# A gated MLP on one Trainium2 core: rows in pieces of 512, 512 and 64 instead of 384, 384 and 320

## The chip, the core and the metric

The kernel runs on one core of a Trainium2 chip. A core has a matrix engine (TensorE, here PE; its weight loads are listed apart, as PEld), three engines for elementwise work (VectorE or DVE, ScalarE or ACT, GpSimd or POOL), and SyncE (SP), which issues DMAs. Engines run their own instruction streams in order and wait for each other on semaphores. The metric is the device time of one execution in microseconds (us), the median over timed runs.

## The reference

One inference step of a one-layer decoder over 1024 prompt rows and 8 x 8 sample rows, 1088 rows in all with the same weights. The layer is a normalisation, one input projection split among three mixers (an RWKV-7 recurrence, latent attention, causal pooling), an output projection, and then the part that matters here, a gated MLP with a short causal convolution:

```python
def conv_ffn(xn, conv_prev, p):          # D_MODEL = 1024, D_FF = 2816, CONV_WIDTH = 3
    Bn, T, _ = xn.shape
    h = xn @ p['w_up']
    up, gate = h[..., :D_FF], h[..., D_FF:]
    gx = jnp.concatenate([conv_prev.astype(h.dtype), gate], axis=1)
    gc = p['conv_b'] + p['conv_w'][0] * gx[:, 0:T]
    for j in range(1, CONV_WIDTH):
        gc = gc + p['conv_w'][j] * gx[:, j:j + T]
    hh = jax.nn.silu(gc) * up
    return hh @ p['w_down'], gx[:, T:]
...
    yf, conv_new = conv_ffn(rmsnorm(x, p['g_ffn']), conv_prev, p)
    x = x + yf
```

The prompt rows begin with zero history; each of the 8 samples begins with its own two cached gate rows. All of it is float32.

## The kernel before

Activations are held transposed: features on the 128 partitions, the 1088 rows along the free dimension, prompt rows 0 to 1023 first and the 64 sample rows behind them. A matmul has a 128 x 128 block of weights as its stationary operand and streams some columns, which are rows of the model, through it; its output goes to one of eight PSUM banks of 512 float32 columns each (`PS[0]` to `PS[7]`, in the trace `bank`).

To keep float32 accuracy, every operand x is split into x_hi (rounded to float32r, a shorter float format) and x_lo = x - x_hi. The helper `product` (lines 198 to 202) issues three matmuls per block: w_hi x_hi, w_lo x_hi and w_hi x_lo. They are lines 200, 201 and 202 in every view. Each matmul has its own weight load.

`CH = [(0, 384), (384, 384), (768, 320)]` cuts the 1088 rows into three pieces. The third holds the last 256 prompt rows and the 64 sample rows. The input projection, the output projection and the MLP all loop over `CH`.

The MLP works through a list `stream` of items, one weight tile of 128 output features each: 22 "gate" items, 22 "up" items (8 blocks of 128 input features each, from `normed2T`) and 48 "down" items (8 for each of six groups of 4, 4, 4, 4, 3 and 3 gate/up pairs, with as many blocks as the group has pairs, from `inner`). The eight down items of a group stand right behind the first gate item of the next group; those of the last group stand at the end.

- SP fetches an item's weights into a ring of three raw buffers (`work` in the trace).
- ACT rounds them to `w_hi` (line 485), DVE subtracts to make `w_lo` (line 490), each two items ahead; the split weights have two buffers.
- PE waits for `w_lo` of its item, and before each piece for the bank that was used eight pieces earlier, and issues three matmuls per block (line 2611). Its order is item, then piece, then block.
- DVE takes the results out of the banks piece by piece: for a gate (`take_gate`, lines 2657 to 2671) it multiplies by the row's inverse norm `rstd` into a buffer laid out for the convolution, prompt columns and sample columns by instructions of their own; `conv` then makes six instructions over all rows. For an up item `inner` (2694 to 2707) multiplies piece by piece into `hraw`, and splits the product in `inner_hi` (ACT, line 2649) and `inner_lo` (line 2706). For a down item it adds to the residual (line 2721).
- ACT makes the tanh of the gate (line 2637). POOL copies the gate's history columns.

What sets the order on each engine is the order of `stream`: one loop per engine over the same list. The down items of a group wait, on PE, for `inner_lo` of the group's last pair.

Of the kernel before, what the change touches and what calls it, by code (L numbers as in the profile page):

```python
# [12 lines left out]
ALU = mybir.AluOpType  # L13
# [9 lines left out]
SEQ = 1024  # L23
NB = 8
TS = 8
NS = NB * TS
T = SEQ + NS
# [21 lines left out]
CH = [(0, 384), (384, 384), (768, 320)]  # L49
# [77 lines left out]
def build(nc, I, outs, upto="all"):  # L127
# [3 lines left out]
    with ctx:  # L131
# [26 lines left out]
        PS = [ctx.enter_context(nc.psum_tensor(f"bank{i}", [P, 512], F32)) for i in range(8)]  # L158
# [39 lines left out]
        def product(pe, out, w, x, first, last):  # L198

            pe.matmul(out, w[0], x[0], start=first, stop=False)  # L200
            pe.matmul(out, w[1], x[0], start=False, stop=False)  # L201
            return pe.matmul(out, w[0], x[1], start=False, stop=last)  # L202
# [76 lines left out]
        with nc.Block() as block:  # L279
# [30 lines left out]
            @block.sync  # L310
            def _(sp):
                for i in range(TT):
                    n = rows_of(i)
                    if i >= XS:
                        sp.wait_ge(t_raw, i - XS + 1)
                        sp.wait_ge(x_sc, i - XS + 1)
                    src = I["x_prompt"][0, i * P:(i + 1) * P, :] if i < TT - 1 else \
                        I["x_sample"].rearrange("b t d -> (b t) d")
                    sp.dma_start(xin[i % XS][0:n, :], src).then_inc(s_x[i % XS], 16)
                    if i == 0:  # L320
                        sp.dma_start(con[:, :], I["c_const"]).then_inc(s_const, 16)
                    if i >= 3:
                        spill_x(sp, i - 3)
                for i in range(2):
                    sp.dma_start(w_in_raw[i], I["w_in"][0].rearrange("(k p) c -> p k c", p=P)[:, :, i * P:(i + 1) * P]
                                 ).then_inc(w_in_sem[i], 16)
                for i in range(TT - 3, TT):
                    spill_x(sp, i)
# [2067 lines left out]
        rstd = sT_[:, R1:R1 + T]  # L2396
# [127 lines left out]

        GROUPS = [4, 4, 4, 4, 3, 3]
        G = max(GROUPS)
        first_of = [sum(GROUPS[:i]) for i in range(len(GROUPS) + 1)]
        stream = []  # L2530
        for gi, n in enumerate(GROUPS):
            for f in range(first_of[gi], first_of[gi] + n):
# [3 lines left out]
                stream.append(("up", f))  # L2536
        stream += [("down", len(GROUPS) - 1, m) for m in range(KD)]
        NW = len(stream)
# [23 lines left out]
        def rows_w(j):  # L2562
            return KD if stream[j][0] != "down" else GROUPS[stream[j][1]]

        def slot_of(f):
            gi = max(i for i in range(len(GROUPS)) if first_of[i] <= f)
            return f - first_of[gi]
# [6 lines left out]
        with nc.Block() as block:  # L2574
# [22 lines left out]
            @block.tensor  # L2597
            def _(pe):
                for j, item in enumerate(stream):
                    pe.wait_ge(w_lo, j + 1)  # L2600
                    if item[0] == "down":
                        pe.wait_ge(f_hl, first_of[item[1] + 1])
                    x = h2 if item[0] == "down" else xn2
                    for c, (t0, n) in enumerate(CH):
                        g = 3 * j + c
                        if g >= 8:
                            pj, pc = divmod(g - 8, 3)
                            done = {"gate": f_gate, "up": f_up, "down": f_dn}[stream[pj][0]]
                            pe.wait_ge(done, 3 * order[pj] + pc + 1)
                        for k in range(rows_w(j)):  # L2610
                            last = product(pe, PS[g % 8][:, 0:n], [w[:, k] for w in wsp[j % 2]],
                                           [v[:, k, t0:t0 + n] for v in x], k == 0, k == rows_w(j) - 1)
                        last.then_inc(f_mm, 1)
# [39 lines left out]
            @block.vector  # L2653
            def _(dve):
                link = chain(dve, f_steps)

                def take_gate(j, f):

                    if f >= 2:
                        dve.wait_ge(f_st, f - 1)  # L2660
                    p_seq, s_seq = seg(gring[f % 2], 2)
                    for c, (t0, n) in enumerate(CH):
                        g = 3 * j + c
                        dve.wait_ge(f_mm, g + 1)
                        k = min(n, SEQ - t0)
                        ins = dve.tensor_tensor(p_seq[:, t0:t0 + k], PS[g % 8][:, 0:k], rstd[:, t0:t0 + k], ALU.mult)  # L2666
                        if c == 2:
                            by_seq = [x.rearrange("p (b t) -> p b t", b=NB)
                                      for x in (PS[g % 8][:, k:k + NS], rstd[:, SEQ:T])]
                            ins = dve.tensor_tensor(s_seq[:, :, 2:], by_seq[0], by_seq[1], ALU.mult)  # L2670
                        ins.then_inc(f_gate, 1)

                def conv(f):
                    p_all = gring[f % 2][:, 0:2 + SEQ]
                    s_all = seg(gring[f % 2], 2)[1]
                    cv_s = cv[:, SEQ:T].rearrange("p (b t) -> p b t", b=NB)
                    dve.wait_ge(f_gate, 3 * f + 3)
                    dve.wait_ge(f_pre, f + 2)
                    for t in range(3):
                        w = vec("conv_w", t * FT + f)  # L2680
                        if t == 0:
                            dve.tensor_scalar(cv[:, 0:SEQ], p_all[:, 0:SEQ], w, vec("conv_b", f), ALU.mult, ALU.add)
                            link(dve.tensor_scalar(cv_s, s_all[:, :, 0:TS], w, vec("conv_b", f), ALU.mult, ALU.add))
                        else:
                            dve.scalar_tensor_tensor(out=cv[:, 0:SEQ], in0=p_all[:, t:t + SEQ], scalar=w,
                                                     in1=cv[:, 0:SEQ], op0=ALU.mult, op1=ALU.add)
                            ins = dve.scalar_tensor_tensor(out=cv_s, in0=s_all[:, :, t:t + TS], scalar=w, in1=cv_s,  # L2687
                                                           op0=ALU.mult, op1=ALU.add)
                            if t == 1:
                                link(ins)  # L2690
                            else:
                                ins.then_inc(f_conv, 1)

                def inner(j, f):
                    dve.wait_ge(f_tanh, f + 1)
                    link(dve.scalar_tensor_tensor(out=hraw, in0=hraw, scalar=1.0, in1=cv, op0=ALU.add,
                                                  op1=ALU.mult))
                    link(dve.tensor_tensor(hraw, hraw, rstd, ALU.mult))
                    for c, (t0, n) in enumerate(CH):
                        g = 3 * j + c  # L2700
                        dve.wait_ge(f_mm, g + 1)
                        dve.scalar_tensor_tensor(out=hraw[:, t0:t0 + n], in0=PS[g % 8][:, 0:n], scalar=0.5,
                                                 in1=hraw[:, t0:t0 + n], op0=ALU.mult, op1=ALU.mult
                                                 ).then_inc(f_up, 1)
                    dve.wait_ge(f_hh, f + 1)
                    dve.tensor_tensor(h2[1][:, slot_of(f)], hraw, h2[0][:, slot_of(f)].bitcast(F32), ALU.subtract
                                      ).then_inc(f_hl, 1)

                ffn_lo(dve, 0)
                ffn_lo(dve, 1)  # L2710
                for j, item in enumerate(stream):
                    if item[0] == "gate":
                        take_gate(j, item[1])
                        conv(item[1])
                    elif item[0] == "up":
                        inner(j, item[1])
                    else:
                        m = item[2]
                        for c, (t0, n) in enumerate(CH):
                            dve.wait_ge(f_mm, 3 * j + c + 1)  # L2720
                            dve.tensor_tensor(xT[:, m, t0:t0 + n], PS[(3 * j + c) % 8][:, 0:n], xT[:, m, t0:t0 + n],  # L2721
                                              ALU.add).then_inc(f_dn, 1)
                    if j + 2 < NW:
                        ffn_lo(dve, j + 2)
# [123 lines left out]
```

## Time and profile before

| | |
|---|---|
| timed runs (us) | 2148.63, 2153.54, 2152.48 |
| median (us) | 2152.48 |
| span of the profiled execution (us) | 2149.3 |
| time of the profiled execution around its span | not given apart |
| TensorE's mean granted clock | 0.948 of full speed |
| PE matmuls, busy share of the span | 93% |
| DVE, ACT, POOL, busy share | 50%, 28%, 15% |

The profile is one execution recorded by the hardware profiler. A line number is that of the kernel, and a helper's line collects all its callers, so the tile names tell stages apart: `normed2T` is read by gate and up items, `inner` by down items, `residualT` is written by down items. `128*128 128x384` is a matmul with a 128 x 128 stationary block and 384 columns. The durations of matmuls and weight loads reach from the first to the last of their work and overlap with their neighbours; the distance from start to start is the rate. Granted clock 1.00 is 2.4 GHz and 0.50 is 1.2 GHz.

### The profile page before, as it was taken

The page shows a single profiled execution, that of the slowest core. Times are in us where ns is not written, and L with a number is a line of the kernel's source. Part 1 is how long each engine was busy: PE and PEld are TensorE (multiplying, and loading weights), DVE is VectorE, ACT ScalarE, POOL GpSimd, SP SyncE. Part 2 cuts the span into 40 slices and gives each one's busy share as a digit, 9 for nine tenths or more (in the row PEclk, how much of TensorE's full clock was granted, in tenths as well). Part 3 has the DMA queues.
Part 4 walks back from the last instruction along what each step waited for, and adds up shares of the span by engine and source line. Part 5 has one row for each costly group of instructions (what it writes and reads, how often), then busy time and mean ns, then how long its engine had stood idle before and what let it go on. Part 6 is the DMA issues. An engine that isn't in the chain of part 4 may idle for free. (4 is left out here: it accounts for less than half of the span.)

```text
span 2149.3 us, 36383 instructions
## 1 busy us (share of the span) xinstructions
PE 1997.6 (93%) x13436; PEld 1752.8 (82%) x13436; DVE 1071.0 (50%) x2312; ACT 605.2 (28%) x1443; POOL 328.5 (15%) x651
## 2 busy tenths in 40 slices
PE   5999989989999659999999897999999999999997
PEld 5999965656666327989985597999999999999996
DVE  5333336754555485566543533553545545545555
ACT  5121224532323334545432432111111111111113
POOL 1000022334444034131310121000000000000000
PEclk8999999989999769999986798999999999999999
DMA  7111113025555100000003211112111121020202
GB/s 233 44 42 49 28 61 73 23 66 152 147 154 148 32 0 2 2 2 2 2 16 111 63 30 30 45 30 64 30 46 53 30 60 41 29 69 16 68 19 104
DMA packets 148250, 119.07 MB, mean 55 GB/s; under 512 B 22900, under 2 KB 136298, under 8 KB 147805
## 3 DMA queue, kind: packets, MB, share of 16 engines
q1 hardware_dynamic: 138189, 97.45, 15.5%
q0 software_dynamic: 9744, 18.78, 3.1%
q8 instruction: 110, 1.80, 0.3%
q14 instruction: 63, 0.52, 0.1%
q10 hardware_dynamic: 144, 0.52, 0.1%
HBM read 102.90 MB, written 11.44 MB: 53 GB/s over the span
## 5 line engine op out<-in xcount | busy, mean ns | idle before, releaser
L200 PE MATMUL bank<-normed2T_hi,w_hi 128*128 128x384 f32 (+1 forms) x1056 | 346.1, 328 | 4.3 <-DVE w_lo L490 4.3
L202 PE MATMUL bank<-normed2T_lo,w_hi 128*128 128x384 f32 (+1 forms) x1056 | 345.7, 327 | 0.0
L201 PE MATMUL bank<-normed2T_hi,w_lo 128*128 128x384 f32 (+1 forms) x1056 | 345.7, 327 | 0.0
L200 PEld LDWEIGHTS bank<-normed2T_hi,w_hi 128*128 128x128 f32 x1056 | 199.1, 189 | 5.5 <-DVE w_lo L490 5.5
L201 PEld LDWEIGHTS bank<-normed2T_hi,w_lo 128*128 128x128 f32 x1056 | 199.1, 189 | 0.0
L202 PEld LDWEIGHTS bank<-normed2T_lo,w_hi 128*128 128x128 f32 x1056 | 199.0, 188 | 0.0
L490 DVE TENSOR_TENSOR w_lo<-work,w_hi 128x1024 fp32r<-128x1024 f32 (+2 forms) x120 | 118.6, 990 | 131.4 <-ACT w_hi L485 130.2
L200 PE MATMUL bank<-inner_hi,w_hi 128*128 128x384 f32 (+1 forms) x528 | 174.5, 330 | 10.2 <-DVE w_lo L490 7.1
L202 PE MATMUL bank<-inner_lo,w_hi 128*128 128x384 f32 (+1 forms) x528 | 173.9, 329 | 0.0
L201 PE MATMUL bank<-inner_hi,w_lo 128*128 128x384 f32 (+1 forms) x528 | 173.7, 329 | 0.0
L200 PE MATMUL bank<-normedT_hi,w_hi 128*128 128x384 f32 (+3 forms) x480 | 158.0, 329 | 5.6 <-DVE w_lo L490 5.6
L485 ACT CAST w_hi<-work 128x1024 fp32r<-128x1024 f32 (+2 forms) x120 | 102.3, 858 | 214.9 <-PE bank L202 209.0
L201 PE MATMUL bank<-normedT_hi,w_lo 128*128 128x384 f32 (+3 forms) x480 | 157.8, 329 | 0.0
L202 PE MATMUL bank<-normedT_lo,w_hi 128*128 128x384 f32 (+3 forms) x480 | 157.7, 328 | 0.0
L2721 DVE TENSOR_TENSOR residualT<-bank,residualT 128x384 f32<-128x384 f32 x144 | 76.1, 534 | 128.0 <-PE bank L202 127.9
L2627 POOL COPY rwkv_streamsT<-work 128x2 f32<-128x2 f32 x22 | 4.1, 186 | 728.0 <-DVE work L2670 728.0
L2637 ACT ACTIVATE rwkv_streamsT<-rwkv_streamsT 128x1088 f32<-128x1088 f32 x22 | 24.5, 1114 | 313.8 <-DVE rwkv_streamsT L2687 313.8
L2666 DVE TENSOR_TENSOR work<-bank,rwkv_streamsT 128x384 f32<-128x384 f32 (+1 forms) x66 | 33.9, 513 | 154.5 <-PE bank L202 152.3
L200 PEld LDWEIGHTS bank<-inner_hi,w_hi 128*128 128x128 f32 x528 | 99.5, 189 | 11.7 <-DVE w_lo L490 8.4
L201 PEld LDWEIGHTS bank<-inner_hi,w_lo 128*128 128x128 f32 x528 | 99.7, 189 | 0.0
L202 PEld LDWEIGHTS bank<-inner_lo,w_hi 128*128 128x128 f32 x528 | 99.6, 189 | 0.0
L200 PEld LDWEIGHTS bank<-normedT_hi,w_hi 128*128 128x128 f32 (+1 forms) x480 | 90.3, 188 | 5.9 <-DVE w_lo L490 5.7
(473 smaller groups left out, 3954.8 us busy)
## 6 DMA issues: line engine op xcount, KB each, us to landing
work<-in_w_up_dram SPq DMA_DIRECT2D x44, 512.0 KB, 3.9
residualT<-in_cache_kv_latent_dram SPq DMA_DIRECT2D x80, 128.0 KB, 2.4
residualT<-in_cache_kv_latent_dram POOLq DMA_DIRECT2D x80, 128.0 KB, 2.6
work<-in_w_in_dram SPq DMA_DIRECT2D x19, 512.0 KB, 3.8
work<-in_w_down_dram SPq DMA_DIRECT2D x32, 256.0 KB, 2.9
weight_ring<-in_cache_kv_latent_dram POOLq DMA_DIRECT2D x48, 128.0 KB, 2.7
weight_ring<-in_cache_kv_latent_dram SPq DMA_DIRECT2D x48, 128.0 KB, 2.4
residualT<-residual_spill SPq DMA_DIRECT2D x1, 4352.0 KB, 16.7
```

The lines of the kernel that those rows point to most:

```text
L200: pe.matmul(out, w[0], x[0], start=first, stop=False)
L201: pe.matmul(out, w[1], x[0], start=False, stop=False)
L202: return pe.matmul(out, w[0], x[1], start=False, stop=last)
L485: act.copy(wsp[i % 2][0][:, 0:m[0], 0:m[1]], raw[:, 0:m[0], 0:m[1]]).then_inc(done, 1)
L490: dve.tensor_tensor(wsp[i % 2][1][:, 0:m[0], 0:m[1]], raw[:, 0:m[0], 0:m[1]], wsp[i % 2][0][:, 0:m[0], 0:m[1]].bitcast(F32), ALU.subtract) ...
L2627: nc.gpsimd.tensor_copy(gend[:, 0:2, f], p_seq[:, SEQ - 2:SEQ])
L2637: nc.scalar.activation(hraw, cv, ACT.Tanh, scale=0.5).then_inc(f_tanh, 1)
L2666: ins = dve.tensor_tensor(p_seq[:, t0:t0 + k], PS[g % 8][:, 0:k], rstd[:, t0:t0 + k], ALU.mult)
L2721: dve.tensor_tensor(xT[:, m, t0:t0 + n], PS[(3 * j + c) % 8][:, 0:n], xT[:, m, t0:t0 + n], ALU.add).then_inc(f_dn, 1)
```

## The change

The MLP alone gets a list of pieces of its own, `CF`, and its four loops go over it: PE's matmuls, and DVE's three ways of taking results. The input and the output projection stay with `CH`. In `take_gate` the third piece holds only sample rows, so the instruction for its prompt columns goes.

```diff
+        CF = [(0, 512), (512, 512), (1024, NS)]      # NS = 64
...
                     x = h2 if item[0] == "down" else xn2
-                    for c, (t0, n) in enumerate(CH):
+                    for c, (t0, n) in enumerate(CF):
                         g = 3 * j + c
...
                     p_seq, s_seq = seg(gring[f % 2], 2)
-                    for c, (t0, n) in enumerate(CH):
+                    for c, (t0, n) in enumerate(CF):
                         g = 3 * j + c
                         dve.wait_ge(f_mm, g + 1)
-                        k = min(n, SEQ - t0)
-                        ins = dve.tensor_tensor(p_seq[:, t0:t0 + k], PS[g % 8][:, 0:k], rstd[:, t0:t0 + k], ALU.mult)
-                        if c == 2:
+                        if c < 2:
+                            ins = dve.tensor_tensor(p_seq[:, t0:t0 + n], PS[g % 8][:, 0:n], rstd[:, t0:t0 + n],
+                                                    ALU.mult)
+                        else:
                             by_seq = [x.rearrange("p (b t) -> p b t", b=NB)
-                                      for x in (PS[g % 8][:, k:k + NS], rstd[:, SEQ:T])]
+                                      for x in (PS[g % 8][:, 0:NS], rstd[:, SEQ:T])]
                             ins = dve.tensor_tensor(s_seq[:, :, 2:], by_seq[0], by_seq[1], ALU.mult)
                         ins.then_inc(f_gate, 1)
```

In `inner` and for the down items (line 2719) the loop's list is replaced in the same way, and nothing else.

On PE, in the first gate item, where the second piece ends and the third begins, before:

```order
L200 MATMUL bank<-normed2T_hi,w_hi 128x384
L201 MATMUL bank<-normed2T_hi,w_lo 128x384
L202 MATMUL bank<-normed2T_lo,w_hi 128x384
L200 MATMUL bank<-normed2T_hi,w_hi 128x320
L201 MATMUL bank<-normed2T_hi,w_lo 128x320
L202 MATMUL bank<-normed2T_lo,w_hi 128x320
```

and in the changed kernel, at the same place:

```order
L200 MATMUL bank<-normed2T_hi,w_hi 128x512
L201 MATMUL bank<-normed2T_hi,w_lo 128x512
L202 MATMUL bank<-normed2T_lo,w_hi 128x512
L200 MATMUL bank<-normed2T_hi,w_hi 128x64
L201 MATMUL bank<-normed2T_hi,w_lo 128x64
L202 MATMUL bank<-normed2T_lo,w_hi 128x64
```

The matmuls are as many as before and stand in the same order; each piece's columns differ.

On DVE, the first gate item, from the two weight splits ahead of it to the convolution's first instructions (`work` is the gate buffer there, `rwkv_streamsT` holds `rstd` and the convolution's output), before:

```order
L490 TENSOR_TENSOR w_lo<-work,w_hi 128x1024 x2
L2666 TENSOR_TENSOR work<-bank,rwkv_streamsT 128x384 x2
L2666 TENSOR_TENSOR work<-bank,rwkv_streamsT 128x256
L2670 TENSOR_TENSOR work<-bank,rwkv_streamsT 128x8x8
L2682 TENSOR_SCALAR rwkv_streamsT<-work,small 128x1024
L2683 TENSOR_SCALAR rwkv_streamsT<-work,small 128x64
```

and in the changed kernel:

```order
L490 TENSOR_TENSOR w_lo<-work,w_hi 128x1024 x2
L2667 TENSOR_TENSOR work<-bank,rwkv_streamsT 128x512 x2
L2672 TENSOR_TENSOR work<-bank,rwkv_streamsT 128x8x8
L2684 TENSOR_SCALAR rwkv_streamsT<-work,small 128x1024
L2685 TENSOR_SCALAR rwkv_streamsT<-work,small 128x64
```

The eviction of 256 prompt columns is gone from the end of the item; the one of 8 x 8 sample columns alone stands between the last matmul and the convolution.

## Rows read from the trace of the kernel before

**Rows 1.** The page: busy time of an engine; TensorE's granted clock in 40 slices.
```profile
PE 1997.6 (93%) x13436; PEld 1752.8 (82%) x13436; DVE 1071.0 (50%) x2312; ACT 605.2 (28%) x1443; POOL 328.5 (15%) x651
...
PEclk8999999989999769999986798999999999999999
```

**Rows 2.** Windows in the MLP: length, busy us per engine (instructions), PEclk, DMA share, GB/s.
```profile
1500.00:1600.00 100.00, 98.83 (x600) 98.57 (x600) 52.36 (x77) 15.25 (x17) 4.29 (x12) 1.00 0.12 35
1600.00:1700.00 100.00, 100.00 (x609) 100.00 (x608) 49.17 (x70) 14.21 (x15) 3.22 (x9) 1.00 0.17 48
```

**Rows 3.** PE groups by shape: xcount | busy us, mean ns | idle before, releasers.
```profile
L200 PE MATMUL bank<-normed2T_hi,w_hi 128*128 128x384 f32 x704 | 237.8, 338 | 4.3 <-DVE w_lo L490 4.3
...
L200 PE MATMUL bank<-normed2T_hi,w_hi 128*128 128x320 f32 x352 | 108.2, 307 | 0.0
...
L200 PE MATMUL bank<-inner_hi,w_hi 128*128 128x320 f32 x176 | 54.3, 308 | 0.0
...
L2172 PE MATMUL bank<-weight_ring,rwkv_streamsT 64*64 64x8 f32 x96 | 11.2, 252 | 0.0
```

**Rows 4.** Timeline of PE, one item's pieces: start us, us, instruction.
```profile
1401.11 0.34 PE L200 MATMUL bank<-normed2T_hi,w_hi 128*128 128x384 f32 x1
...
1405.27 0.31 PE L200 MATMUL bank<-normed2T_hi,w_hi 128*128 128x320 f32 x1
...
1408.78 0.34 PE L200 MATMUL bank<-normed2T_hi,w_hi 128*128 128x384 f32 x1
```

**Rows 5.** PEld groups by shape: 128, 96 and 64 columns of weights.
```profile
L200 PEld LDWEIGHTS bank<-normed2T_hi,w_hi 128*128 128x128 f32 x1056 | 199.1, 189 | 5.5 <-DVE w_lo L490 5.5
...
L200 PEld LDWEIGHTS bank<-normedT_hi,w_hi 128*96 128x96 f32 x24 | 3.9, 161 | 0.2
...
L1055 PEld LDWEIGHTS bank<-weight_ring,work 128*64 128x64 f32 x432 | 22.9, 136 | 12.3 <-issue 11.1 <-DVE weight_ring L942 0.5
```

**Rows 6.** Timeline of PE in the recurrence: plain float matmuls of 128 columns.
```profile
837.10 1.28 PE L1952 MATMUL bank<-work 128*128 128x128 f32 x10
838.22 0.39 PE L1952 MATMUL bank<-weight_ring 128*128 128x128 f32 x2
```

**Rows 7.** Timeline of PE in the samples' recurrence: matmuls of 8 columns.
```profile
1131.40 1.42 PE L2172 MATMUL bank<-weight_ring,rwkv_streamsT 64*64 64x8 f32 x12
```

**Rows 8.** Waits of PE, 1300 to 2095 us: waited, times, longest.
```profile
PE bank L200 <- DVE w_lo L490: 11.4, 6, 4.3
...
PE bank L200 <- issue: 3.1, 1, 3.1
```

**Rows 9.** Timeline of PE, first to second down item of two groups.
```profile
1438.29 0.31 PE L202 MATMUL bank<-inner_lo,w_hi 128*128 128x320 f32 x1
1439.76 0.44 PE L200 MATMUL bank<-inner_hi,w_hi 128*128 128x384 f32 x1 [1.17 <-DVE w_lo L490]
...
1989.11 0.31 PE L202 MATMUL bank<-inner_lo,w_hi 128*128 128x320 f32 x1
1991.84 0.44 PE L200 MATMUL bank<-inner_hi,w_hi 128*128 128x384 f32 x1 [2.42 <-DVE w_lo L490]
```

**Rows 10.** Timeline of DVE, a gate's last piece to `w_lo`; the last up piece.
```profile
1432.66 0.42 DVE L2666 TENSOR_TENSOR work<-bank,rwkv_streamsT 128x256 f32<-128x256 f32 x1 [2.96 <-PE bank L202]
1433.00 0.21 DVE L2670 TENSOR_TENSOR work<-bank,rwkv_streamsT 128x64 f32<-128x64 f32 x1
...
1439.01 0.69 DVE L490 TENSOR_TENSOR w_lo<-work,w_hi 128x512 fp32r<-128x512 f32 x1 [1.69 <-ACT w_hi L485]
...
2082.75 0.49 DVE L2702 SCALAR_TENSOR_TENSOR rwkv_streamsT<-bank,rwkv_streamsT 128x320 f32<-128x320 f32 x1 [1.45 <-PE bank L202]
```

**Rows 11.** Windows at both clocks: the recurrence, the samples, the last group's start.
```profile
845.00:860.00 15.00, 15.00 (x142) 12.51 (x141) 9.96 (x38) 6.18 (x19) 8.75 (x24) 1.00 0.01 3
1117.00:1168.00 51.00, 48.66 (x266) 34.13 (x264) 14.03 (x21) 7.02 (x18) 2.49 (x2) 0.50 0.07 17
...
2086.40:2089.80 3.40, 3.40 (x12) 3.40 (x12) 0.56 (x1) 0.00 (x0) 0.00 (x0) 0.50 0.20 58
```

More of the change, by code:

```diff
@@ L2698, in inner @@
                     link(dve.tensor_tensor(hraw, hraw, rstd, ALU.mult))
-                    for c, (t0, n) in enumerate(CH):
+                    for c, (t0, n) in enumerate(CF):
                         g = 3 * j + c
@@ L2718, in _ @@
                         m = item[2]
-                        for c, (t0, n) in enumerate(CH):
+                        for c, (t0, n) in enumerate(CF):
                             dve.wait_ge(f_mm, 3 * j + c + 1)
```

## The prediction

> **What bounds the kernel now.** I read the page first: TensorE (PE) is busy in 1997.6 of 2149.3 us and its clock digits are 9 almost everywhere in the second half of the span [rows 1]. Then busy time by windows: in two windows of the gated MLP, PE is busy 98.8 and 100 of 100 us, at clock 1.00, while VectorE (DVE) is busy half of the time [rows 2]. So the MLP is a chain of matmuls, and what it lasts is the number of matmuls times their spacing. The groups by shape give the number: the 320-column piece has 352 + 176 matmuls in each of the three lines of `product`, 1584 in all; the 384-column piece has twice as many [rows 3]. The mean of one there (338, 307 ns) is not the spacing, since matmuls overlap. The spacing comes from the timeline: 24 matmuls of the second 384-column piece start between 1401.11 and 1405.27, 24 of the 320-column piece between 1405.27 and 1408.78 [rows 4]. That is 4.16 / 24 = 173.3 ns and 3.51 / 24 = 146.3 ns. I call one matmul of each of the three pieces a triple: 2 x 173.3 + 146.3 = 492.9 ns, and 1584 x 492.9 ns = 781 us, nearly the whole stage.
>
> **The columns alone cost nothing.** From 320 to 384 columns the spacing grows by 27.1 ns, 0.423 ns a column, with 10.9 ns beside it. On that line 512 columns take 173.3 + 128 x 0.423 = 227.5 ns and 64 columns 146.3 - 256 x 0.423 = 37.9 ns. The triple would be 492.9 ns again: 1088 columns and three matmuls, before and after. For 512 columns I take the line, an estimate one step past its rows; its low end is 216.6 ns, if the 10.9 ns were not paid there, which is 2 x 10.9 x 1584 = 35 us less. Nothing in these rows speaks for more.
>
> **The weight load decides.** Every matmul has a weight load (PEld) of its own, 1056 of them in one line for 1056 matmuls, and it must fit under the matmul before it. Under 320 columns it does, since the spacing there is still on the line. Under 64 it needs a price of its own, and three rows bear on it. First, how long a load lasts depends on its columns: 189 ns with 128, 161 ns with 96, of the same kind of data, and 136 ns with 64 [rows 5]; that is 28 / 32 = 0.875 ns a column, so 128 columns stream in 112 ns and the rest of the 189 is latency. Second, plain float matmuls with 128 columns on both sides start 1.12 us / 10 = 112 ns apart, where load and matmul could each be the bound [rows 6]. Third, where a matmul has only 8 columns and cannot be the bound, matmuls with 64-column loads still start (1.42 - 0.25) / 11 = 106 ns apart, at half clock (the 0.25 us is one matmul) [rows 3, 7, 11]; at full clock and twice the columns that is 106 ns again. So 64-column matmuls should start 106 to 112 ns apart, and I take 112, which two of the rows give. Bounds from both sides: 37.9 ns, if the load is hidden after all, and 189 ns, if each load is waited for in full. Nothing below the columns' own line is possible unless the line itself breaks.
>
> The Trainium skill, "TensorE: Matmul & The Clock Gate", section "Back-to-back issue gap", has a rule that speaks against this price: at full clock the gap is the columns over 2.4 GHz plus 2.5 ns, and its table gives 1 to 64 columns about 60 cycles. By that rule, an estimate, a triple goes from 461 to 457 ns and the change would be worth -6 us. The trace departs from it already at 384 columns, with 173.3 ns measured where the rule has 162.5; no row of this trace shows it at 64 columns with 128-column loads.
>
> The sum of this part: 2 x 227.5 + 112 = 567.0 ns a triple, 74.1 ns more than now; 1584 x 74.1 ns = **117.4 us more**. These lie on the path in full, because PE has no idle time to give.
>
> **The stalls at a group's start shrink.** PE waits for `w_lo` 11.4 us in all and 3.1 us once for nothing shown [rows 8]. Four times this is the gap between the first and second down item of a group of four: the last start is at 1438.29, the next at 1439.76, 1.47 us instead of 0.15, so 1.33 us lost; once, in a group of three, it is 1989.11 to 1991.84, 2.58 us lost [rows 9]. The chain behind it runs on DVE from the end of the gate's last piece: evict 256 columns, evict the 64 sample columns, convolve, ScalarE's tanh and cast, then the DVE subtract that makes `w_lo` [rows 10]. The change works on both sides. The chain loses its 256-column eviction, 1433.00 - 1432.66 = 0.34 us. The first down item that PE has to work on meanwhile grows by 12 x 74.1 ns = 0.89 us (9 x 74.1 = 0.67 us in groups of three). So 1.23 of 1.33 us goes four times, 1.01 of 2.58 us once; the last wait, at the stage's end, hangs on the last up piece and loses about the difference between evicting 320 and 64 columns, 0.49 - 0.21 = 0.28 us. Together **6.2 us less**. What is late next there is the same `w_lo`, by 0.1 us and 1.6 us.
>
> **What I cost at nothing.** DVE evicts 512 + 512 + 64 columns instead of 384 + 384 + 320, one instruction fewer per gate; DVE is half idle [rows 2], and a bank is needed again only eight pieces later. If that cover went, PE would show waits for the lines 2667, 2704 and 2723 of the new kernel. No DMA, no ScalarE cast and no weight split changes in size or number, and no wait is added to any queue.
>
> **Sum.** +117.4 - 6.2 = +111.2 us. The profiled execution's span is 2149.3 us; what lies around it isn't given, but the three timed runs lie from 2148.6 to 2153.5 and their median, 2152.5, is 3.2 us above it. I add the difference to the median: **2263.7 us**, 5.2% slower. With 106 ns for the 64 columns it would be 9 us less. With 512 columns at 216.6 ns, 35 us less: 2229. With the 10.9 ns that the line carries beside the columns put on the load too (123 ns), 17 us more: 2281. So the likeliest case has a range of 2229 to 2281.
>
> **Rivals.**
> - *The load is hidden (not slower).* Place: the 64-column piece; price 37.9 ns a matmul, so triples don't change, and only the shorter eviction chain stays: 5 x 0.34 + 0.28 = 2.0 us off, **2150.5 us**. It decides if 64-column matmuls start less than about 40 ns apart. For it: PE takes loads ahead of matmuls, and everything in the MLP is on the column line today. Against it: [rows 5] and above all [rows 7], where nothing but the load can set 106 ns. 6 in 100.
> - *Load and matmul don't overlap.* Then 112 + 37.9 = 150 ns: 1584 x 112.1 = 177.6 us, less 6.9 us of stalls, **2323 us**. Against it: in [rows 7] two or more such terms don't fit into 106 ns. With 189 ns it would be 2384. 6 in 100.
> - *The clock falls.* In the 64-column piece the array streams a quarter of the time or so. Where matmuls of 8 columns ran for 51 us, PE was busy 48.7 us and the clock was 0.50 all the same; with 64 to 256 columns in the stretch 845 to 860 it was 1.00 [rows 11]. If each of the 44 gate and up items lost one stretch like that of 2086.4 to 2089.8 (3.4 us at 0.50, half of it lost), that is 44 x 1.7 = 75 us on top: **2338 us**. Against it: the piece lasts 24 x 112 ns = 2.7 us and is followed at once by 11 us of dense matmuls. 6 in 100.
>
> **How the numbers follow.** The forecast holds 82 in 100, the rivals 6 each. The range 2229 to 2325 takes the likeliest case's own range, what lies above it and the second rival, and leaves out the first and the third with a small tail of the forecast. A measurement of this kernel can tell about 0.2% (4.3 us) from no change. Only the first rival ends there, with a small part of it faster: faster 1, same 5, slower 94 in 100.
>
> **What would show it.** Right: 1584 matmuls of 128x64 that start 106 to 112 ns apart at clock 1.00, with 512-column ones 227 ns apart; gate and up items of 24 x 567 ns = 13.6 us instead of 11.8; PE's waits for `w_lo` near 5 us instead of 11.4. Wrong: a spacing near 38 or 150 ns, clock digits below 9 in the MLP, or new waits of PE for DVE's evictions. If the 512-column spacing is off the line, the size is wrong though the step is right.

## The result and the profile after

The changed kernel takes 2268.3 us (2265.6 to 2268.5, four runs) against 2152.1 us for the kernel before (2148.6 to 2153.5, four runs): 1.0539 times as long, with a 95% interval of 1.0524 to 1.0553, or +116.2 us where +111.2 was forecast. The span of the profiled execution is 2266.5 us, 117.2 us longer than before. The first and the last matmul of the MLP tell where these lie, before and then in the changed kernel:

```profile
1323.41 0.69 PE L200 MATMUL bank<-normed2T_hi,w_hi 128*128 128x384 f32 x1 [4.34 <-DVE w_lo L490]
...
2123.18 0.31 PE L202 MATMUL bank<-inner_lo,w_hi 128*128 128x320 f32 x1
```

```profile
1325.34 0.80 PE L200 MATMUL bank<-normed2T_hi,w_hi 128*128 128x512 f32 x1 [4.34 <-DVE w_lo L490]
...
2240.50 0.28 PE L202 MATMUL bank<-inner_lo,w_hi 128*128 128x64 f32 x1
```

The MLP went from 799.8 to 915.2 us, 115.4 more; another 1.9 us lies ahead of it, where the two kernels are the same.

In the middle of the MLP PE now has no idle time, but its weight loads do. Two windows of the MLP in the changed kernel, columns as in [rows 2]:

```profile
1500.00:1600.00 100.00, 100.00 (x521) 85.13 (x519) 47.69 (x60) 14.05 (x14) 3.13 (x9) 1.00 0.12 35
1600.00:1700.00 100.00, 100.00 (x530) 85.29 (x530) 37.01 (x58) 11.11 (x14) 1.94 (x6) 1.00 0.16 45
```

In 1600 to 1700 PE does 530 matmuls where it did 609, and the clock is 1.00 as before. A busy share of 100% is thus no sign that the array streams all the time: a matmul's record also covers its wait for its weights (0.28 us for 64 columns in the rows below, and 0.19 for the one whose weights were there). What it cost is seen in the start times. The timeline of PE over one item of the changed kernel (the second 512-column piece begins at 1401.75, the third piece at 1407.25, the next item at 1409.84, and that item's third piece and end at 1420.92 and 1423.52):

```profile
1401.75 0.39 PE L200 MATMUL bank<-normed2T_hi,w_hi 128*128 128x512 f32 x1
...
1407.02 0.39 PE L202 MATMUL bank<-normed2T_lo,w_hi 128*128 128x512 f32 x1
1407.25 0.19 PE L200 MATMUL bank<-normed2T_hi,w_hi 128*128 128x64 f32 x1
1407.28 0.28 PE L201 MATMUL bank<-normed2T_hi,w_lo 128*128 128x64 f32 x1
...
1409.29 0.28 PE L201 MATMUL bank<-normed2T_hi,w_lo 128*128 128x64 f32 x1
...
1409.84 0.48 PE L200 MATMUL bank<-normed2T_hi,w_hi 128*128 128x512 f32 x1
1410.16 0.39 PE L201 MATMUL bank<-normed2T_hi,w_lo 128*128 128x512 f32 x1
...
1420.92 0.19 PE L200 MATMUL bank<-normed2T_hi,w_hi 128*128 128x64 f32 x1
...
1423.52 0.48 PE L200 MATMUL bank<-normed2T_hi,w_hi 128*128 128x512 f32 x1
```

From 1407.28 to 1409.29 there are 18 steps between 64-column matmuls: 2.01 / 18 = 111.7 ns each, where 112 was forecast. From 1401.75 to 1407.25 there are 24 of 512 columns, 229.2 ns each, where the line through [rows 4] gave 227.5. The edges tell the mechanism: from the first 64-column matmul to the next start it is 0.03 us, and from the first 512-column matmul behind the piece 0.32 us. The loads below say why. The whole item lasts 1423.52 - 1409.84 = 13.68 us, 570.0 ns a triple, against 567.0 forecast and 492.9 before. That is a gate or up item. In the down items, a third of all triples, a triple went from 499 to 577 ns (the median item of four blocks from 5.99 to 6.92 us), so the difference is nearly the same.

The weight loads of the changed kernel by shape, to hold against [rows 5]:

```profile
L200 PEld LDWEIGHTS bank<-normed2T_hi,w_hi 128*128 128x128 f32 x1056 | 200.5, 190 | 34.7 <-DVE w_lo L490 5.5
L201 PEld LDWEIGHTS bank<-normed2T_hi,w_lo 128*128 128x128 f32 x1056 | 200.4, 190 | 28.3
```

One load lasts what it did, 190 ns. Their timeline at the start and at the end of the 64-column piece from 1407.25 to 1409.84:

```profile
1407.02 0.19 PEld L200 LDWEIGHTS bank<-normed2T_hi,w_hi 128*128 128x128 f32 x1
1407.25 0.19 PEld L201 LDWEIGHTS bank<-normed2T_hi,w_lo 128*128 128x128 f32 x1
1407.36 0.19 PEld L202 LDWEIGHTS bank<-normed2T_lo,w_hi 128*128 128x128 f32 x1
...
1409.82 0.19 PEld L200 LDWEIGHTS bank<-normed2T_hi,w_hi 128*128 128x128 f32 x1
1409.93 0.19 PEld L201 LDWEIGHTS bank<-normed2T_hi,w_lo 128*128 128x128 f32 x1
1410.16 0.19 PEld L202 LDWEIGHTS bank<-normed2T_lo,w_hi 128*128 128x128 f32 x1
```

Inside the piece they start 0.11 us apart, although the matmuls between them have only 64 columns to stream. The load of the first 64-column matmul (1407.25) starts at 1407.02, 0.23 us ahead of it, together with the last 512-column matmul, and is covered. The load of the first 512-column matmul behind the piece (1409.84) starts only at 1409.82, so that matmul has to wait for it.

PE's waits in the MLP of the changed kernel, as [rows 8] for the one before:

```profile
PE bank L200 <- DVE w_lo L490: 5.7, 2, 4.3
PE bank L200 <- issue: 2.8, 1, 2.8
```

The wait for `w_lo` fell from 11.4 to 5.7 us. Of its two occurrences the 4.3 us one is the start of the MLP and was there before; the other is the second down item of the group of three:

```profile
2088.11 0.28 PE L202 MATMUL bank<-inner_lo,w_hi 128*128 128x64 f32 x1
2089.78 0.50 PE L200 MATMUL bank<-inner_hi,w_hi 128*128 128x512 f32 x1 [1.40 <-DVE w_lo L490]
```

Instead of 2.73 us from start to start it is 1.67 [rows 9]; the four waits in groups of four are gone from the list.

### The profile page after: what moved, and what is told of

Read it like the earlier page. It is cut to its first block and busy times, and to the rows that moved or that the text cites. A ratio compares the mean times of both kernels' runs of the same rounds, so it can differ in the third digit from the quotient of the medians.

```text
span 2266.5 us, 36361 instructions
## 1 busy us (share of the span) xinstructions
PE 2122.0 (94%) x13436; PEld 1741.9 (77%) x13436; DVE 1071.5 (47%) x2290; ACT 605.6 (27%) x1443; POOL 327.4 (14%) x651
## 5 line engine op out<-in xcount | busy, mean ns | idle before, releaser
L200 PE MATMUL bank<-normed2T_hi,w_hi 128*128 128x512 f32 (+1 forms) x1056 | 375.3, 355 | 4.3 <-DVE w_lo L490 4.3
L201 PE MATMUL bank<-normed2T_hi,w_lo 128*128 128x512 f32 (+1 forms) x1056 | 373.9, 354 | 0.0
L202 PE MATMUL bank<-normed2T_lo,w_hi 128*128 128x512 f32 (+1 forms) x1056 | 371.9, 353 | 0.0
L200 PE MATMUL bank<-inner_hi,w_hi 128*128 128x512 f32 (+1 forms) x528 | 188.5, 357 | 4.2 <-issue 2.8
L201 PE MATMUL bank<-inner_hi,w_lo 128*128 128x512 f32 (+1 forms) x528 | 188.1, 356 | 0.0
L202 PE MATMUL bank<-inner_lo,w_hi 128*128 128x512 f32 (+1 forms) x528 | 187.0, 356 | 0.0
L2723 DVE TENSOR_TENSOR residualT<-bank,residualT 128x512 f32<-128x512 f32 x144 | 76.2, 535 | 152.7 <-PE bank L202 152.7
L201 PEld LDWEIGHTS bank<-inner_hi,w_lo 128*128 128x128 f32 x528 | 100.5, 190 | 15.7
L202 PEld LDWEIGHTS bank<-inner_lo,w_hi 128*128 128x128 f32 x528 | 100.4, 190 | 15.7
L2667 DVE TENSOR_TENSOR work<-bank,rwkv_streamsT 128x512 f32<-128x512 f32 x44 | 30.4, 692 | 152.7 <-PE bank L202 152.7
```

What stands on the lines that cost most here:

```text
L2667: ins = dve.tensor_tensor(p_seq[:, t0:t0 + n], PS[g % 8][:, 0:n], rstd[:, t0:t0 + n], ALU.mult)
```

## The experiments

Theory L: a matmul starts no sooner after the one ahead than its own weight load allows, 112 ns for 128 weight columns of these types, and a piece of few columns can't cover that. The rivals are named with each run. The kernel before was run beside each of them. The changed kernel was not, so a difference from its 2268.3 us compares two sessions; the kernel before took 2151.4 to 2152.6 us in them.

**A third piece of 128 columns.** At 64 columns a load of 112 ns and a stream at a quarter of the rate (107 ns) look alike. Twice the columns tell them apart.

```diff
+        CF = [(0, 512), (512, 448), (960, 128)]     # kernel before, CF in the MLP's four loops
```

> The pieces are 512, 448 and 128 columns (64 prompt and the 64 sample rows in the third). Theory L (a float32r matmul can't start before its own 128-column weight load, about 112 ns after the last one): 128-column matmuls stand 112 ns apart like 64-column ones, a triple is 231 + 200 + 112 = 543 ns against 493 before and 570 with 64 columns, so 1584 x 50 ns = +80 us less about 6 us of stalls: 2226 us. Rival N (narrow float32r matmuls stream their columns at a quarter of the rate, which at 64 columns is also 107 ns): 128-column matmuls stand 213 ns apart or more, a triple is 644 ns, and the time is about 2380 us.

Measured: 2224.3 us, 1.0339 times the kernel before (1.0324 to 1.0355). In the timeline of the third piece, 18 steps lie between these rows:

```profile
1400.10 0.27 PE L201 MATMUL bank<-normed2T_hi,w_lo 128*128 128x128 f32 x1
...
1402.11 0.27 PE L201 MATMUL bank<-normed2T_hi,w_lo 128*128 128x128 f32 x1
```

That is 111.7 ns again, for twice the columns. The narrow piece has a floor, not a rate. Rival N's 2380 us is out.

**Half the weight columns.** The same 64-column piece with loads half as wide.

```diff
-                            last = product(pe, PS[g % 8][:, 0:n], [w[:, k] for w in wsp[j % 2]],
+                            m = P if c < 2 else P // 2
+                            last = product(pe, PS[g % 8][0:m, 0:n], [w[:, k, 0:m] for w in wsp[j % 2]],
```

> As the changed kernel, but the 64-column piece uses only the first 64 of the 128 weight columns, so its loads are half as wide, and the sample rows of half the features are left out in the MLP. Streamed columns and the number of matmuls and loads stay. Theory L: 64-column matmuls stand 53 to 58 ns apart instead of 112, a triple is 52 to 57 ns shorter, 1584 x that is 82 to 90 us: 2178 to 2186 us. Rival N (the slow streaming of narrow matmuls is the bound): spacing stays 107 to 112 ns and the time at 2268 us.

Measured: 2191.4 us, 1.0188 (1.0173 to 1.0204), 76.9 us less than the changed kernel's 2268.3. The loads by shape, and then the timeline of the 64-column matmuls with 18 steps between the rows:

```profile
L200 PEld LDWEIGHTS bank<-normed2T_hi,w_hi 128*64 128x64 f32 x352 | 48.4, 138 | 1.9
```

```profile
1408.61 0.22 PE L201 MATMUL bank<-normed2T_hi,w_lo 128*64 128x64 f32 x1
...
1409.66 0.22 PE L201 MATMUL bank<-normed2T_hi,w_lo 128*64 128x64 f32 x1
...
1409.95 0.48 PE L200 MATMUL bank<-normed2T_hi,w_hi 128*128 128x512 f32 x1
...
1422.39 0.48 PE L200 MATMUL bank<-normed2T_hi,w_hi 128*128 128x512 f32 x1
```

The load's record falls from 190 to 138 ns, by 52, and the matmuls stand 1.05 / 18 = 58.3 ns apart instead of 111.7, by 53. Columns streamed and instructions are the same, so the weight columns set the spacing. The edit also halves the rows that a narrow matmul writes, so by itself it doesn't tell the load from the output. The load rows of the changed kernel do: the wait stands ahead of a matmul, where its load is, and not behind it. The time is 5 us above the upper end expected: the spacing came out at the expectation's upper end, and with shorter down items the waits at a group's start came back. PE's waits in the MLP of this kernel:

```profile
PE bank L200 <- DVE w_lo L490: 8.1, 6, 4.3
```

An item lasts 1422.39 - 1409.95 = 12.44 us, 518.3 ns a triple, 51.7 less than in the changed kernel: 1584 x 51.7 ns = 81.9 us less, and with 2.4 us more of waits 79.5 us less. The medians gave 76.9, which the intervals allow (0.15% each way), and the profiled spans 80.0 (2266.5 and 2186.5).

**The narrow piece between wide matmuls.** If loads could run several matmuls ahead, the time that a 512-column matmul leaves over would cover its narrow neighbours.

```diff
-                    for c, (t0, n) in enumerate(CF):
-                        ...                          # wait for the bank of piece c
-                        for k in range(rows_w(j)):
-                            last = product(...)
-                        last.then_inc(f_mm, 1)
+                    for cs in ((0,), (1, 2)):
+                        ...                          # wait for the banks of all c in cs
+                        for k in range(rows_w(j)):
+                            for c in cs:
+                                last = product(...)
+                                if k == rows_w(j) - 1:
+                                    last.then_inc(f_mm, 1)
```

> As the changed kernel, but the second 512-column piece and the 64-column piece are interleaved by weight block: three matmuls of 512 columns, then three of 64. Theory L with one load ahead of the running matmul: nothing is gained, since the load behind a 64-column matmul still has only that matmul to hide under; 2268 us, up to 5 us more because both pieces are now evicted at the item's end. Rival Q (loads run several matmuls ahead): per block six loads of 112 ns are 672 ns and fit under 3 x 231 + 3 x 38 = 807 ns, a triple falls to about 500 ns, and the time to about 2155 us.

Measured: 2274.7 us, 1.0563 (1.0547 to 1.0579), 6.4 us more than the changed kernel and 1.4 more than the 5 us allowed for, though the two intervals overlap. One weight block of the interleaved pieces on PE's timeline:

```profile
1404.56 0.48 PE L200 MATMUL bank<-normed2T_hi,w_hi 128*128 128x512 f32 x1
1404.88 0.40 PE L201 MATMUL bank<-normed2T_hi,w_lo 128*128 128x512 f32 x1
1405.11 0.39 PE L202 MATMUL bank<-normed2T_lo,w_hi 128*128 128x512 f32 x1
1405.34 0.19 PE L200 MATMUL bank<-normed2T_hi,w_hi 128*128 128x64 f32 x1
1405.37 0.28 PE L201 MATMUL bank<-normed2T_hi,w_lo 128*128 128x64 f32 x1
1405.48 0.28 PE L202 MATMUL bank<-normed2T_lo,w_hi 128*128 128x64 f32 x1
1405.59 0.48 PE L200 MATMUL bank<-normed2T_hi,w_hi 128*128 128x512 f32 x1
```

The block lasts 1.03 us, 343 ns for one matmul of each width, against 229.2 + 111.7 = 340.9 in the changed kernel; rival Q's 807 / 3 = 269 is out. The first narrow one has its load covered (0.03 us), and the first wide one behind pays it (0.32 us). So only one load is done ahead of the running matmul, and this order doesn't help. Gate and up items take 13.76 us instead of 13.68, 3.5 us in 44 of them, and the waits for `w_lo` are 7.0 us instead of 5.7; what is left of the 6.4 is within the noise.

**A third piece of 256 columns.** This asks where the floor ends: 256 columns need 119 ns on the column line.

```diff
+        CF = [(0, 448), (448, 384), (832, 256)]     # kernel before, CF in the MLP's four loops
```

> The pieces are 448, 384 and 256 columns (192 prompt and the 64 sample rows in the third), all else as in the kernel before. Theory L: a matmul lasts the longer of its columns' time (10.9 ns + 0.423 ns a column) and the load's 112 ns; 256 columns need 119 ns and lie above it, so a triple is 200 + 173 + 119 = 492 ns and the time stays at 2151 to 2154 us. Rival F: the fixed 10.9 ns comes on top of the load (123 ns for 256 columns), 1584 x 4 ns = 6 us more, 2158 us.

Measured: 2150.7 us, 1.0000 (0.9991 to 1.0009). On PE's timeline, 9 steps of the 448-column piece and 18 of the third piece:

```profile
1399.04 0.36 PE L201 MATMUL bank<-normed2T_hi,w_lo 128*128 128x448 f32 x1
...
1400.84 0.36 PE L201 MATMUL bank<-normed2T_hi,w_lo 128*128 128x448 f32 x1
...
1405.51 0.28 PE L201 MATMUL bank<-normed2T_hi,w_lo 128*128 128x256 f32 x1
...
1407.63 0.28 PE L201 MATMUL bank<-normed2T_hi,w_lo 128*128 128x256 f32 x1
```

With 256 columns it is 117.8 ns, on the line and not on top of the load, and with 448 it is 200.0. That rules out rival F. It also shows that this cut is free: 448, 384, 256 costs what 384, 384, 320 does.

**The weight split ahead of the convolution.** This tests the stall term by itself, in the kernel before with its own pieces.

```diff
 # ACT
                     if item[0] == "gate":
+                        if j + 2 < NW:
+                            ffn_hi(act, j + 2)
                         gate(j, item[1])
+                        continue
 # DVE
                         take_gate(j, item[1])
+                        if j + 2 < NW:
+                            ffn_lo(dve, j + 2)
                         conv(item[1])
+                        continue
```

> The kernel before with its pieces of 384, 384 and 320; in a gate item ACT rounds the weights of the item after next before its tanh and DVE makes their low part right behind the gate's eviction, ahead of the convolution. It tests the stall term alone. If the wait at a group's start hangs on the convolution that stands ahead of that split, four waits of 1.33 us and one of 2.58 us go: 7.9 us less, 2144 us, and PE's wait for w_lo falls from 11.4 to about 4 us. Rival: the convolution is only pushed behind, and the up item or the next down items wait in its place; 2150 to 2154 us.

Measured: 2139.5 us, 0.9940 (0.9927 to 0.9954): 13.1 us less than the kernel before, and less than the changed one. DVE's timeline from the gate's last piece on, to hold against [rows 10]:

```profile
1431.29 0.43 DVE L2669 TENSOR_TENSOR work<-bank,rwkv_streamsT 128x256 f32<-128x256 f32 x1 [2.96 <-PE bank L202]
1431.63 0.21 DVE L2673 TENSOR_TENSOR work<-bank,rwkv_streamsT 128x64 f32<-128x64 f32 x1
1432.00 0.69 DVE L490 TENSOR_TENSOR w_lo<-work,w_hi 128x512 fp32r<-128x512 f32 x1 [0.15 <-ACT w_hi L485]
1432.61 0.82 DVE L2685 TENSOR_SCALAR rwkv_streamsT<-work,small 128x1024 f32<-128x1024 f32 x1
```

The split starts 0.71 us after the start of the 256-column eviction instead of 6.35. PE's waits for it in the MLP of this kernel:

```profile
PE bank L200 <- DVE w_lo L490: 4.3, 1, 4.3
```

All five waits inside the stage are gone, 7.9 us from start to start. The gain is larger than the 7.9 us expected; its interval is 9.9 to 15.7 us, and the profiled spans differ by 11.4 (2149.3 and 2137.9). The traces tell where these 11.4 lie. The MLP's first and last matmul in this kernel:

```profile
1322.43 0.69 PE L200 MATMUL bank<-normed2T_hi,w_hi 128*128 128x384 f32 x1 [4.34 <-DVE w_lo L490]
...
2111.85 0.31 PE L202 MATMUL bank<-inner_lo,w_hi 128*128 128x320 f32 x1
```

That is 789.4 us instead of 799.8, 10.4 less: the 7.9 of the waits and 2.5 in the spacing of the matmuls. The other 1.0 lies ahead of the MLP, where the edit changes nothing. The largest part of the 2.5 is the clock. At the start of the last group PE fell to half clock before [rows 11]; here, in the 3.4 us right behind the same wait, it did not:

```profile
2076.00:2079.40 3.40, 3.38 (x19) 3.40 (x20) 0.94 (x2) 0.00 (x0) 0.00 (x0) 1.00 0.20 58
```

The first 60 matmuls behind that wait took 11.6 us before and 10.1 here, so this stretch was worth 1.5 us. Nothing shows that it is the split's doing: the wait ahead of it, 3.39 us from start to start, is the same in both, and in the next run, which has the early split too, the clock did fall there. So the trace shows 7.9 us for the split itself, as expected; what the medians gave beyond the spans' 11.4 is within their interval.

**The early split with 256 and with 64 columns.**

> The pieces of 448, 384 and 256 and the early split of the gate items together. The early split alone gave 2139.5 us; the pieces alone should give nothing. 2138 to 2141 us if the two are independent; a shorter last eviction would have nothing left to shorten.

> The changed kernel with 512, 512 and 64 columns and the early split of the gate items. It tests whether the stalls at a group's start were already absorbed by the longer down items: then only the one wait of 1.5 us in the group of three is left to win, and 2265 to 2268 us come out. If the stalls are still there in another form, the 13 us that the early split gave in the kernel before come here too: 2255 us.

Measured: 2139.8 us with 256 columns, 0.9947 (0.9933 to 0.9960), the same as the early split alone; and 2266.1 us with 64 columns, 1.0537 (1.0523 to 1.0552), 2.1 us less than the changed kernel, a difference that the two intervals don't tell from none. With 256 columns the place behind the last group's wait was at half clock:

```profile
2074.80:2078.20 3.40, 3.40 (x11) 3.09 (x10) 0.62 (x1) 0.00 (x0) 0.00 (x0) 0.50 0.22 58
```

The median is the same all the same, so it can't tell such a stretch. With 64 columns the one wait that was left in the group of three is gone, and the traces' MLP is 1.5 us shorter (913.7 and 915.2 us). The edit that was worth 13 us in the kernel before is thus worth about that one wait in the changed kernel: the longer down items had absorbed the others, and nothing else of the 116 us is seen to hang on the order of the splits.

## Why the prediction was right

**The columns alone cost nothing.** Confirmed by the pieces of 448, 384 and 256: ratio 1.0000. The line through 320 and 384 columns held at 256 (119.2 by it, 117.8 measured) and missed 512 by 1.7 ns (229.2 for 227.5), which makes 2 x 1.7 x 1584 = 5.4 us that the sum had at nothing. The low end of 216.6 ns was not met.

**The weight load decides.** This is the step that carries the sum, and its price was 112 ns; 111.7 was measured. Half a load halved it, twice the columns left it. The load's price could be read before the change from [rows 5 to 7], mostly from stages other than the MLP, because in them, as in the runs, it went with the weight columns (and the clock). The rows gave 106 to 112 ns; that 112 was the better end rests on two of three rows, and the other end would have been 9 us off.

**The sum.** 570.0 ns a triple instead of 567.0 is 1584 x 3.0 = 4.8 us, nearly all from the 512-column matmuls; the forecast's +111.2 us and this make 116.0, where 116.2 were measured. That it is so close is luck in part: medians are good to about 3 us here, and in the traces the MLP itself got 115.4 us longer.

**The stalls.** 6.2 us were to go; PE's waits in the MLP, the two lines of the list together, fell from 14.5 to 8.5 us, by 6.0. The wait that was to be left in the group of three, 2.58 - 1.01 = 1.57 us, is 1.67 - 0.11 = 1.56. The early split confirmed the chain: with the convolution out of the way these waits went.

**The rivals.** The load is not hidden: 64-column matmuls that each bring a load of 128 weight columns stand 111.7 ns apart. The Trainium skill, "TensorE: Matmul & The Clock Gate", section "Back-to-back issue gap", has about 60 cycles for 64 columns, an estimate of 25 ns at 2.4 GHz, which here only the first matmul of a piece comes near, with its load already done (0.03 us). The prediction was wrong to read that section as speaking against its price: it gives the figure for a matmul by itself and says that it is too low for small pieces in a stream of loads and matmuls. Load and matmul do overlap, by one matmul: the 64-column spacing was not 150 ns. The clock didn't fall in the narrow pieces: it is 1.00 in the windows above, which hold some seven items each. Behind the MLP's first matmuls the one stretch at 0.50 inside the stage is at the last group's start, as before:

```profile
2197.50:2200.90 3.40, 3.34 (x8) 2.69 (x9) 0.42 (x1) 0.00 (x0) 0.00 (x0) 0.50 0.20 58
```

**What was costed at nothing.** DVE's evictions of 512 columns hold nobody up: no wait of PE in the MLP names an eviction.

## What to carry to other kernels

Where each matmul brings its own weights, as here, it cost the longer of two times, its columns and its weight load. Read both from the trace by start-to-start distance, the load's from a stage with short matmuls, as many weight columns and the same granted clock. Look for the crossing (here between 128 and 256 columns) before cutting the columns: the one other cut into three without a piece below it (448, 384, 256) cost nothing. An engine that is busy nearly all the time can still lose time at a few joints, 7.9 us here: look there for what stands ahead of the instruction that is waited for, and whether it has to.

## What the runs showed of the hardware

- Float32r matmuls with 128 new weight columns each start 111.7 ns apart in a narrow piece, at 64 and at 128 columns alike; with 64 weight columns it is 58.3 ns.
- Only one weight load is done ahead: 512- and 64-column matmuls alternating by weight block took 343 ns a pair, against 340.9 in separate pieces, and a load starts together with the matmul ahead of its own (1407.02 us in the changed kernel's rows).
- Float32r matmuls of 256, 320, 384 and 448 columns (117.8, 146.3, 173.3 and 200.0 ns) cost about 11 ns beside 0.42 ns a column; at 512 it is 229.2 ns, 1.7 more, for which no run shows a cause.
- A narrow piece counts as busy time on PE, since a matmul's record covers its wait for the load: between 1600 and 1700 us the busy share is 100% in both kernels [rows 2], while a gate or up item got 16% longer (570.0 against 492.9 ns a triple).
